# Expert products of 64 + 64 slots: the second half as two column tiles of 32

**Trace summary.** The page is one execution under the profiler, slowest core; times in us unless marked ns, Lnnn a source line. Parts: engine busy times, 40 slices in busy tenths (PEclk is TensorE's granted clock), DMA queues, the critical chain, the costliest instruction groups (busy, mean ns, idle before and its releaser), DMA issues.

```text
span 1268.6 us, 15421 instructions
## 1 busy us (share of the span) xinstructions
PE 1166.5 (92%) x5840; PEld 720.1 (57%) x5840; DVE 486.1 (38%) x869; ACT 258.5 (20%) x503; POOL 234.7 (19%) x168
## 2 busy tenths in 40 slices
PE   4899999999999999789999998989998979999993
PEld 4889889889889777533333332454444533333331
DVE  6301431422427610452232116564767362222126
ACT  4122123123123220200011011322424200011011
POOL 5323222222223241030000004410000120000004
PEclk8899999899999999889999999999999989999997
DMA  6131232222222123664999966020020485999925
GB/s 270 67 149 52 67 116 83 66 102 98 67 100 100 47 87 133 279 238 133 345 343 369 351 226 202 14 119 1 1 102 32 168 329 150 346 341 360 321 75 215
DMA packets 38354, 211.30 MB, mean 167 GB/s; under 512 B 5312, under 2 KB 5440, under 8 KB 29328
## 3 DMA queue, kind: packets, MB, share of 16 engines
q1 hardware_dynamic: 21168, 151.26, 32.8%
q10 hardware_dynamic: 12384, 42.12, 10.2%
q0 software_dynamic: 4736, 17.04, 3.7%
HBM read 307.78 MB, written 34.73 MB: 270 GB/s over the span
## 4 chain that ended last, share of the span: by engine, by line
PE 67%; DVE 12%; issue 11%; POOL 5%; ACT 3%; DMA 2%; ACTq 1%; POOLq 0%; DVEq 0%
PE ps L781 20%; PE ps L1011 17%; PE ps L1030 9%; POOL ring_r L2088 4%; PE ps L1135 3%; PE ps L1077 3%; PE ps L999 2%; PE ps L899 2%; PE ps L787 2%; DVE arena L2008 2%; DVE arena L2005 2%; DMA xT<-slot_rows 2%; PE ps L988 1%; PE ps L949 1%; ACT arena L1440 1%
## 5 line engine op out<-in xcount | busy, mean ns | idle before, releaser
L1011 PE MATMUL ps<-ring,xT 128*64 128x512 f32 x640 | 230.3, 609 | 6.4 <-DVE xT L1480 6.4
L781 PE MATMUL ps<-x_hi,ring_r 128*128 128x264 f32 x1024 | 191.0, 287 | 2.5 <-DVE xT L1480 2.5
L2088 POOL TENSOR_TENSOR ring_r<-ring,ring_r 128x1024 fp32r<-128x1024 f32 x56 | 134.8, 2420 | 288.9 <-ACT ring_r L1227 288.9
L1011 PE MATMUL ps<-arena,xT 128*64 128x512 f32 x384 | 169.1, 593 | 0.0
L781 PEld LDWEIGHTS ps<-x_hi,ring_r 128*128 128x128 f32 x1024 | 160.4, 190 | 3.1 <-issue 2.9
L1480 DVE TENSOR_TENSOR xT<-ps,gains 128x512 f32<-128x512 f32 (+1 forms) x92 | 57.3, 664 | 252.9 <-PE ps L999 237.6
L781 PE MATMUL ps<-xT_r,ring_r 128*128 128x264 f32 x512 | 146.1, 285 | 0.0
L781 PE MATMUL ps<-ring_r,x_hi 128*128 128x512 f32 x384 | 126.4, 412 | 11.6 <-POOL ring_r L2088 11.6
L1011 PEld LDWEIGHTS ps<-ring,xT 128*64 128x64 f32 x640 | 72.6, 140 | 96.0 <-issue 92.1
L1030 PE MATMUL ps<-arena 128*64 128x512 f32 x512 | 120.2, 612 | 6.4 <-ACT arena L1353 6.4
L781 PEld LDWEIGHTS ps<-xT_r,ring_r 128*128 128x128 f32 x512 | 97.0, 189 | 0.1
(11 more groups left out here) (252 smaller groups left out, 1519.9 us busy)
## 6 DMA issues: line engine op xcount, KB each, us to landing
ring<-in_w_gu SPq DMA_DIRECT2D x46, 2048.0 KB
arena<-in_w_down SPq DMA_DIRECT2D x74, 1024.0 KB
arena<-in_w_gu SPq DMA_DIRECT2D x28, 2048.0 KB
ring<-in_w_ret SPq DMA_DIRECT2D x48, 512.0 KB, 3.6
xT<-slot_rows ACTq DMA_DIRECT2D x60, 256.0 KB, 10.1
slot_out<-arena ACTq DMA_DIRECT2D x60, 256.0 KB, 7.0
slot_rows<-arena ACTq DMA_DIRECT2D x8, 1024.0 KB, 4.2
ring<-in_w_ret_out SPq DMA_DIRECT2D x16, 512.0 KB, 4.5
```

The costliest lines, as they stand in the source:

```text
L781: last = mm(dst, a_parts[x], b_parts[y], start=(start and n == 0), stop=(stop and n == 2))
L1011: last = mm(ps[cols, b, :], xgT[:, k % 2, c, cols], by_row(gu(j))[:, c, :], start=(c == 0), stop=(c == KT - 1))
L2088: G.tensor_tensor(w_lo[slot][:, m], w_raw[slot][:, m], w_hi[to][:, m], ALU.subtract).then_inc(lo_made, 1)
```

**Starting point.**

| what | value |
|---|---|
| median of 2 runs | 1270.1 us (1269.82 to 1270.38) |
| span of the profiled execution | 1268.6 us |
| TensorE matmul, busy over the span | 1166.5 us (92%) |
| TensorE weight load, busy over the span | 720.1 us (57%) |
| VectorE / ScalarE / GpSimd, busy | 486.1 / 258.5 / 234.7 us |
| 600 to 700 us (first expert stage): TensorE busy, granted clock | 100.00 us, 1.00 |
| the same stretch: DMA share, rate | 1.00, 345 GB/s |
| 1100 to 1200 us (second expert stage): TensorE busy, granted clock | 100.00 us, 1.00 |

**Reference program.**

```python
def hier_moe(h, w_group, w_router, w_gate, w_up, w_down):
    ...
    gates = jnp.sum(jax.nn.one_hot(expert_idx, N_EXPERTS, dtype=jnp.float32) * weights[..., None], axis=1)
    a = jnp.einsum('td,edf->tef', t, w_gate)      # 16 experts, 1024 -> 256
    u = jnp.einsum('td,edf->tef', t, w_up)
    hid = jax.nn.silu(a) * u * gates[:, :, None].astype(t.dtype)
    y = jnp.einsum('tef,efd->td', hid, w_down)    # 256 -> 1024
    return y.reshape(b, l, d)
```

**Change tried.**

`halves_of`, which gave the two products of a pair, becomes `tiles_of`, which gives three: the first block's 64 slots, then slots 64 to 95 and 96 to 127 of the second block, both against the second block's weights. Both the gate/up and the down products use it. Operands, results, waits and signals are otherwise the same.

```diff
+QUARTER = 32
...
-        def halves_of(k):
+        def tiles_of(k):
 
             for n, (_, j) in enumerate(PASSES[k]):
-                yield slice(BLK * n, BLK * n + BLK), j
+                width = BLK if n == 0 else QUARTER
+                for at in range(BLK * n, BLK * n + BLK, width):
+                    yield slice(at, at + width), j
...
                     for c in range(KT):
-                        for cols, j in halves_of(k):
+                        for cols, j in tiles_of(k):
                             last = mm(ps[cols, b, :], xgT[:, k % 2, c, cols], by_row(gu(j))[:, c, :],
                                       start=(c == 0), stop=(c == KT - 1))
...
                         for c in range(2):
-                            for cols, j in halves_of(k):
+                            for cols, j in tiles_of(k):
                                 last = mm(ps[cols, b, :], hidT[:, c, cols], down[:, j % W_SLOTS, c, 512 * n:512 * n + 512],
                                           start=(c == 0), stop=(c == 1))
```

**Estimate beforehand.** The prediction took TensorE as the bound in the expert stages. Lost overlap of 0.86 us and two 0.10 us switches per pair, over 384 pairs, added 407 us to 1270 us: 1677, taken as 1670 us, range 1430 to 1740.

**Effect.** Change in run time: +33.0%.

The changed kernel takes 1689.5 us (1689.23 to 1689.84, 2 runs) against 1270.1 us before: a ratio of 1.330, with a 95% interval of 1.327 to 1.333. It is 419.4 us slower.

A forecast was written before the change was run, and what follows sets the result against it.

The forecast's parts named there:

- TensorE is the bound there, and nothing hides the loss: In both expert stages TensorE is busy 100 of 100 us at clock 1.00, so added time shows in full.
- The halves no longer overlap, 0.86 us more per pair: In each expert pair, the 64-wide tile takes 0.86 us, then the two 32-wide tiles another 0.86 us.
- Two switches of 0.10 us per pair: In each expert pair, the array empties before another tile shape enters, twice, at about 0.10 us each.
- a switch may be slightly cheaper: Reason given for taking 1670 us as the forecast time instead of the summed 1677 us.
- The sum, +407 us, taken as 1670 us: Over 384 expert pairs, 1.06 us more each gives +407 us; 1270 + 407 = 1677, taken as 1670 us.
- The middle case: In expert pairs, shapes mix but a third tile adds one 0.43 us start: +165 us, about 1435 us.
- The strongest other outcome: In expert pairs, tiles on disjoint columns start together, a pair stays 0.86 us: 1271 us; chance of within 2%: 0.14.

The follow-up runs named there:

- run 16: Not a label: 16 counts wide records. That run put all first-half products before the second half's, against the changed kernel; 1610.2 us.

**Why the prediction was right, and where it was off.**

**The main cause.** In this kernel, column tiles ran side by side only where they had the same width. With one tile of 64 and two of 32, the wide tile and the narrow ones take turns: a pair of expert products takes 1.99 us instead of 0.86 us, and 384 pairs cost 419 us (1270.1 to 1689.5 us). With all tiles 32 wide, four products per pair instead of three, the kernel took 1268.4 us, ratio 1.0001 (0.9986 to 1.0016). So it is the mixture of widths that costs, and not the third product or the narrow tile. The only widths mixed in one pair were 64 and 32.

**TensorE is the bound there, and nothing hides the loss.** Right in the main. TensorE was busy 100 of 100 us from 600 to 700 us before and after, at a granted clock of 1.00 (2.4 GHz), and 418 of the 419 us lie in the two expert stages. Over the whole first stage, though, its idle time fell from 8.0 to 4.4 us, so 3.6 us were hidden: 3.1 us of the 8.0 had been two waits for the transfer of a round's rows, which are gone in the kernel after. The DMA share in the stretch from 600 to 700 us fell from 1.00 to 0.47.

**The halves no longer overlap, 0.86 us more per pair.** Right, and the larger part. A round of 12 pairs grew from 11.69 to 25.06 us, of which 10.3 us is this. With the same widths but all wide products ahead of all narrow ones, the kernel took 1610.2 us: most switches gone (5 of 23 a round are left), the overlap still lost. In that run 16 wide records fill 7.0 us and the narrow ones begin behind them.

**Two switches of 0.10 us per pair.** Right in kind, too small in size. The prediction took the switch from the border between 64-column products and full-width transposes, where the weight load starts about 0.10 us late, and counted only that. The changes of width measure 0.13 us each (3.1 us over 23 of them in a round; 0.65 us over 5 in the run with two stretches). The second record behind a switch is late as well: in the run with narrow tiles in the down products alone, a tile's first two gate/up records started 0.48 us apart behind the switch (711.73, 712.21) and its later ones 0.43 us apart. Why was not tried. The prediction's rounding, "a switch may be slightly cheaper", went the wrong way.

**The sum, +407 us, taken as 1670 us.** The steady pair costs 1.13 us more, not 1.06; the switches are the term that was too small. Over 384 pairs that would be 433 us; measured were 419 us, 1.09 per pair. So the sum is as close as it is partly by luck, since something else took 14 us off. Most of that can be read. A round grew by 13.37 us and not by 12 x 1.13, as the last half of each group already paid a switch before (about 5 us over 32 rounds). The first gate/up product of each stage ran partly below full clock before, and took longer for it: 10.07 and 8.78 us, against 7.09 us for the next one of the same size (granted clock 0.70 from 567.6 to 577.7 us, and 0.50 from 1045 to 1047 us). These two grew by 7.5 and 7.1 us instead of 8.8 us, 3 us less together. The hidden 3.6 us above are the third part. How the rest divides was not tried.

**The middle case, a third tile in program order costing one more start of 0.43 us, +165 us.** Wrong as a mechanism. Four tiles of one width start within 0.02 us of each other, with nothing added. Starts do not follow the program either: with two tiles of 64 and all products of the first ahead of all of the second, the second tile's first record started beside the 13th of the first tile's 16. That run took 1431.1 us, 162 us slower, and its price is of another kind: the second tile runs beside the last four records of the first, and the other 12 stay uncovered.

**The strongest other outcome, independent tiles whatever their widths, 1271 us.** It did not happen between 64 and 32. Between four tiles of 32 it is what happened (1268.4 us).

The Trainium skill, page "TensorEngine Tiling (Array Packing)", section "Key Properties", says that changing the tiling mode, not just the tile, drains TensorE, and that different tiles can load weights and multiply in parallel. The traces agree with the first: the weight-load path is idle 0.81 to 0.84 us at a change of width against 0.28 us without one. With the second they agree for tiles of equal width, four of which start within 0.02 us; a tile of 64 and one of 32 did not overlap. Its page "TensorE: Matmul & The Clock Gate", section "The mechanism", says that matmuls start strictly in program order; the run with two grouped tiles of 64 shows otherwise, since a record of the second tile started at 709.77 us, and ones of the first, earlier in the program, at 710.19, 710.62 and 711.05 us. The time of the gate/up products bears it out: one took 6.97 us to the transposes behind it in the kernel before (591.90 to 598.87) and 12.17 us in that run (601.05 to 613.22). That is 12 starts of 0.43 us more, where starts in program order would have added 15. The measurement decides.

**What to carry to other kernels.**

Give all column tiles that are to run side by side the same width, down to the narrowest that one of them needs: four of 32 cost the same as two of 64, while one of 64 beside two of 32 more than doubled a pair. Other widths were not run. If two widths must be used, keep each in one long stretch, which saves the switches (79 us here) but not the overlap (341 us stayed). Alternate the products of tiles that should overlap closely in the program: here a tile's work ran beside no more than the last two float32 products of the other.

**What the runs showed of the hardware that was not expected.**

- The second tile overtakes queued matmuls of the first: its first record started before the last three of the first tile's 16, and the last four (two products) were covered. So the overlap is limited not by the program's order of starts, but by how far ahead the next tile's work stands: 12 uncovered records per gate/up product, 162 us.
- Two more products per pair, with their weight loads, are free: 1268.4 against 1269.0 us. The four loads of a step fit into 0.13 us, as in this row of the run with all tiles 32 wide:

```profile
700.34 0.13 PEld L1014 LDWEIGHTS ps<-ring,xT 128*32 128x32 f32 x4 [0.30 <-issue]
```
